# A hybrid decoder layer on one core: work moved across the borders of its stages, and masked queries left out of the score products

**Profiler page.** How to read it: one execution, slowest core, us unless ns; L and a number is a source line. 1 busy time by engine, 2 the same in 40 slices (tenths; PEclk the granted TensorE clock), 3 DMA queues, 4 the chain that set the end, 5 groups by cost and what they waited for, 6 DMA issues and landing times. The chain is left out here.

```text
span 2775.0 us, 37513 instructions
## 1 busy us (share of the span) xinstructions
PE 2554.7 (92%) x11978; PEld 2065.2 (74%) x11978; DVE 1489.5 (54%) x1860; ACT 1052.3 (38%) x1402; POOL 984.8 (35%) x562
## 2 busy tenths in 40 slices
PE   7999998999999999969999995999799849999995
PEld 5888876888888888847777764888588737777784
DVE  6379954442000000057777775775434488888894
ACT  6234311211111111137777672000121137887884
POOL 2211121111112211127777783433233134344453
PEclk9999999999999999969999997999899869999998
DMA  6233321111222222143333317776544259897883
GB/s 190 76 108 111 110 75 59 35 57 50 71 72 72 76 71 72 57 98 97 94 89 101 100 33 225 201 213 182 155 175 151 106 211 336 292 302 251 299 278 89
DMA packets 240178, 377.29 MB, mean 136 GB/s; under 512 B 23488, under 2 KB 140224, under 8 KB 231904
## 3 DMA queue, kind: packets, MB, share of 16 engines
q1 hardware_dynamic: 223168, 331.13, 36.5%
q0 software_dynamic: 13536, 41.96, 5.9%
q10 hardware_dynamic: 3392, 3.15, 0.5%
HBM read 315.15 MB, written 112.39 MB: 154 GB/s over the span
## 5 line engine op out<-in xcount | busy, mean ns | idle before, releaser
L363 PE MATMUL p_main<-hT_hi,p_w_hi 128*128 128x512 f32 x1504 | 596.3, 396 | 0.0
L363 PE MATMUL p_main<-hT_hi,p_w_lo 128*128 128x512 f32 x1504 | 586.6, 390 | 0.0
L363 PE MATMUL p_main<-hT_lo,p_w_hi 128*128 128x512 f32 x1504 | 586.2, 390 | 0.0
L98 POOL TENSOR_TENSOR p_w_hi<-p_w_raw,ones_col 128x1024 fp32r<-128x1024 f32 x49 | 94.9, 1937 | 904.1 <-PE p_main L363 710.5
L1031 POOL TENSOR_TENSOR at_p_lo<-at_probs,at_p_hi 128x1024 fp32r<-128x1024 f32 (+1 forms) x160 | 347.9, 2187 | 130.6 <-ACT at_p_hi L1204 130.4
L363 PEld LDWEIGHTS p_main<-hT_lo,p_w_hi 128*128 128x128 f32 x1504 | 283.1, 188 | 61.1 <-issue 3.9
L363 PEld LDWEIGHTS p_main<-hT_hi,p_w_hi 128*128 128x128 f32 x1504 | 283.0, 188 | 61.2 <-issue 3.9
L363 PEld LDWEIGHTS p_main<-hT_hi,p_w_lo 128*128 128x128 f32 x1504 | 282.8, 188 | 59.6
L916 DVE COPY p_gate_bias_now<-p_gate_bias 128x1 f32 (+1 forms) x24 | 3.6, 153 | 470.4 <-ACT p_arena L686 470.4
L1242 DVE TENSOR_REDUCE at_least<-at_a 128x1 f32<-128x512 f32 (+2 forms) x320 | 181.0, 604 | 114.2 <-PE at_a L1112 94.5
L2348 DVE TENSOR_TENSOR ex_in_lo<-ex_raw_in,ex_in_hi 128x1024 fp32r<-128x1024 f32 x184 | 216.9, 1222 | 44.8 <-ACT ex_in_hi L2277 44.6
(11 more groups left out here) (293 smaller groups left out, 5000.1 us busy)
## 6 DMA issues: line engine op xcount, KB each, us to landing
ex_raw_in<-in_w_dram SPq DMA_DIRECT2D x92, 1024.0 KB
ex_raw_out<-in_w_dram SPq DMA_DIRECT2D x46, 1024.0 KB
p_w_raw<-in_w_in_dram SPq DMA_DIRECT2D x49, 512.0 KB, 4.6
branch_gates<-p_arena SPq DMA_DIRECT2D x96, 256.0 KB, 2.1
me_gate<-branch_gates SPq DMA_DIRECT2D x32, 768.0 KB, 7.3
me_w_raw<-in_w_branch_dram SPq DMA_DIRECT2D x16, 768.0 KB, 9.7
me_y_lo<-branch_out SPq DMA_DIRECT2D x12, 1024.0 KB, 10.1
p_arena<-in_x_dram SPq DMA_DIRECT2D x16, 512.0 KB, 3.9
```

What stands on the lines that cost most here:

```text
L98: pool.tensor_tensor(hi[:, :, :], raw[:, :, :], ones_col[:, 0:1, None].broadcast_to([P, KD, P]), ALU.mult).then_inc(weights["split_hi"], 1)
L363: m = nc.tensor.matmul(main[c][:, :], w[b][:, k, :], h[:, k, cols], start=(n == 0), stop=(n == 3 * KD - 1))
```

**Timings so far.**

| what | value |
| --- | --- |
| TensorE (PE) busy over the span | 2554.7 us, 92% |
| VectorE (DVE), ScalarE (ACT), GpSimd (POOL) busy | 54%, 38%, 35% |
| PE busy in 1300 to 1600 us (attention) | 97.46, 97.80, 97.63 us of each 100 |
| ACT, DVE, POOL busy in 1300 to 1400 us | 71.24, 77.42, 77.58 us |
| PE busy in 1180 to 1220 us (projection to attention) | 14.69 us of 40, granted clock 0.50 from 1190 |
| PE busy in 1660 to 1690 us (attention to merge) | 4.25 us of 30 |
| PE busy in 1960 to 1980 us (merge to output projection) | 5.79 us of 20 |
| PE busy in 2200 to 2260 us (routing) | 22.62 us of 60 |
| one edge memset on DVE, four in a row | 1.76 us, issued about 2.2 us apart |
| twelve group masks in the routing, on DVE | three lots of 1.27 us |
| DVE from the end of the experts' reduction to the last row of the plan | 2240.4 to 2245.0 us |
| one rounding or subtraction of 128x1024 on POOL, ACT, DVE | 1.94, 1.06, 1.22 us |

**Computes.**

```python
def hybrid_mixer(h, ...):                       # x: 2048 rows of 1024, float32
    z = h @ w_in                                # q, k, v, forget gate, p, u, sv, gates
    ...
    y_a = forgetting_attention(q, k, v, log_f)  # 8 heads of 64
    y_b = multiscale_pool(p, w_pool, s_pool)
    y_c = spatial_gating(gelu(u, sv), g_sgu, w_sgu, b_sgu)
    merged = gates[0] * (y_a @ w_branch[0]) + gates[1] * (y_b @ w_branch[1]) + gates[2] * (y_c @ w_branch[2])
    return merged @ w_out

def forgetting_attention(q, k, v, log_f):
    ...
        s = q_block @ keys.T * scale + c[queries] - c[keys]
        s = where(query >= key, s, -inf)
        out = softmax(s) @ values

x = x + hybrid_mixer(rms_norm(x), ...)
h = rms_norm(x)                                 # then 32 experts in 4 groups
x = x + sum over the 2 chosen experts of gate * ((silu(h @ w1[e]) * (h @ w3[e])) @ w2[e])
```

**Patch.** These places change.

- `project`: the last small product of the pooling branch is issued after the first chunk of the next feature tile instead of right after the last pooling chunk.
- `attend`, start: the constant edge rows of head 0's buffers are set chunk by chunk, those of head 1 by GpSimd; the loads and PE wait for the first chunk's edges and two of the four frames.
- `attend`, scores: on the diagonal the tile u = 1 leaves out another 128 queries in its two score products and in its mask product, from the third step on.
- `attend`, end: during the last head the first chunk of branches 1 and 2 and the first two weight tiles of `merge` are loaded; those two pieces and the first weight tile are split into parts.
- The buffers for this live over both stages: attention's `q_a[0]`, `q_b[0]`, `k_a[0]`, `k_b[0]` are also the merge's first `y_hi` and `y_lo` of branches 1 and 2 (the last head uses the other set).
- `merge`: the branches go in the order 1, 2, 0, and the first loads in a new order.
- `project_out`: the first two tiles of the merged rows are split by ACT and DVE ahead of the weights, instead of by POOL.
- `route`: group masks in one operation instead of four; the table of experts is worked out with the blocks on the partitions (2 columns instead of 68) and turned into rows by four small products.
- `route`: the rows of the plan are set after the first four of 32 placing steps instead of before all.

```diff
@@ -459,7 +459,7 @@
                     chunk(T_P + k // NCH, T_P + k // NCH, k % NCH)
                 if k == 0:
                     head_sums(NCH - 1, QK_TILES * NCH - 1)
-                if k >= 1:
+                if 1 <= k < GROUPS * NCH:
                     pool_product(k - 1)
             def su_pair(g):
@@ -469,6 +469,8 @@
                         chunk(T_SU, t, s)
                     else:
                         chunk(T_SU + 1, t + 1, 0)
+                    if s == 0 and isinstance(g, int):
+                        pool_product(GROUPS * NCH - 1)
                     if s >= 1:
                         c = s - 1
                         pe.wait_ge(bank_free[c], t + 1)
...
+        early = [ahead["y_hi"][0], ahead["y_hi"][1], ahead["y_lo"][0], ahead["y_lo"][1]]
+        q_a, q_b, k_a, k_b = ([e, sb(n, [P, S], F32R)] for n, e in zip(("q_a1", "q_b1", "k_a1", "k_b1"), early))
...
+            pool.wait_ge(edges_set[0], 4 * NCH + 1)
+            pool.memset(k_a[1][HD:KA, :].bitcast(F32), 0.0).then_inc(edges_set[1], 1)
+            pool.wait_ge(edges_set[1], 1)
+            pool.memset(q_a[1][HD:KA, :].bitcast(F32), 0.0).then_inc(edges_set[1], 1)
+            pool.wait_ge(edges_set[1], 2)
+            pool.memset(q_a[1][HD:HD + 2, :].bitcast(F32), 1.0).then_inc(edges_set[1], 1)
+            pool.wait_ge(edges_set[1], 3)
+            pool.memset(k_a[1][ROW_M:KA, :].bitcast(F32), -1.0).then_inc(edges_set[1], 1)
+            pool.wait_ge(edges_set[1], 4)
+            pool.memset(v_one[1][:, :, 2 * HD:2 * HD + 1].bitcast(F32), 1.0).then_inc(edges_set[1], 1)
+            pool.wait_ge(edges_set[1], 5)
...
+            pool.wait_ge(ahead["w_loaded"][0], 16)
+            pool.tensor_tensor(ahead["w_hi"][0][:, :, :], ahead["raw"][0][:, :, :],
+                               ones_col[:, 0:1, None].broadcast_to([P, N_BR * BR_K, P]), ALU.mult).then_inc(ahead["w_split_hi"], 1)
+            pool.wait_ge(ahead["w_split_hi"], 1)
+            pool.tensor_tensor(ahead["w_lo"][0][:, :, :], ahead["raw"][0][:, :, :], ahead["w_hi"][0][:, :, :],
+                               ALU.subtract).then_inc(ahead["w_split"], 1)
...
-                    sp.wait_ge(edges_set[b], 4)
+                    sp.wait_ge(edges_set[b], 4 * c + 1 if h == 0 else 1)
...
+                if t == STEPS - PER_HEAD + 2:
+                    sp.wait_ge(scored, STEPS - PER_HEAD)
+                    for j in range(2):
+                        sp.dma_start(ahead["y_lo"][j][:, :].bitcast(F32).rearrange("p (k s) -> p k s", k=BR_K),
+                                     scratch["y"][ORDER[j]].rearrange("k p s -> p k s")[:, :, 0:CH]).then_inc(ahead["y_loaded"][j], 16)
+                    w_view = w_branch.rearrange("o b (k p) n -> p (o b k) n", p=P)
+                    for b in range(2):
+                        sp.dma_start(ahead["raw"][b][:, :, :], w_view[:, :, b * P:(b + 1) * P]).then_inc(ahead["w_loaded"][b], 16)
...
+                    if h == 0:
+                        pe.wait_ge(edges_set[0], 4 * (i // TPC + 1))
...
+                if t == 0:
+                    pe.wait_ge(frames_set, 4)
...
                 diag = kt >= 4 * c
                 for u in range(2):
+                    first = left + (u * P if diag and t >= 2 else 0)
                     keys = slice((kt + u) * P, (kt + u + 1) * P)
-                    queries = slice(c * CH + left, (c + 1) * CH)
-                    nc.tensor.matmul(st_ps[t % 2][:, u, left:CH], k_a[b][0:KA, keys], q_a[b][0:KA, queries], start=True, stop=False)
-                    m = nc.tensor.matmul(st_ps[t % 2][:, u, left:CH], k_b[b][:, keys], q_b[b][:, queries], start=False, stop=not diag)
+                    queries = slice(c * CH + first, (c + 1) * CH)
+                    nc.tensor.matmul(st_ps[t % 2][:, u, first:CH], k_a[b][0:KA, keys], q_a[b][0:KA, queries], start=True, stop=False)
+                    m = nc.tensor.matmul(st_ps[t % 2][:, u, first:CH], k_b[b][:, keys], q_b[b][:, queries], start=False, stop=not diag)
                     if diag:
-                        reach = (u + 1) * P
-                        m = nc.tensor.matmul(st_ps[t % 2][:, u, left:left + reach], ident_r[:, :], wide[:, 2 * P - reach:2 * P], start=False, stop=True)
+                        reach = (u + 1) * P - (first - left)
+                        m = nc.tensor.matmul(st_ps[t % 2][:, u, first:first + reach], ident_r[:, :], wide[:, 2 * P - reach:2 * P], start=False, stop=True)
                 m.then_inc(scored, 1)
...
+                if t == 0:
+                    pe.wait_ge(edges_set[0], 4 * NCH + 1)
...
-            pe.wait_ge(frames_set, 4)
-            pe.wait_ge(edges_set[0], 5)
+            pe.wait_ge(frames_set, 2)
...
+                if t == STEPS:
+                    for j in range(2):
+                        act.wait_ge(ahead["y_loaded"][j], 16)
+                        nc.scalar.copy(ahead["y_hi"][j][:, :], ahead["y_lo"][j][:, :].bitcast(F32)).then_inc(ahead["y_high"], 1)
...
-            for b in range(2):
-                dve.memset(q_a[b][HD:KA, :].bitcast(F32), 0.0).then_inc(edges_set[b], 1)
-                dve.memset(k_a[b][HD:KA, :].bitcast(F32), 0.0).then_inc(edges_set[b], 1)
-                if b == 0:
+            def edges(c):
+                cols = slice(c * CH, (c + 1) * CH)
+                dve.memset(k_a[0][HD:KA, cols].bitcast(F32), 0.0).then_inc(edges_set[0], 1)
+                dve.memset(q_a[0][HD:KA, cols].bitcast(F32), 0.0).then_inc(edges_set[0], 1)
+                dve.wait_ge(edges_set[0], 4 * c + 2)
+                dve.memset(q_a[0][HD:HD + 2, cols].bitcast(F32), 1.0).then_inc(edges_set[0], 1)
+                dve.memset(k_a[0][ROW_M:KA, cols].bitcast(F32), -1.0).then_inc(edges_set[0], 1)
+            edges(0)
+            dve.tensor_copy(ident_r[:, :], ident[:, :]).then_inc(frames_set, 1)
+            dve.wait_ge(consts, 4)
+            dve.tensor_copy(mask[:, :], mask_f[:, :]).then_inc(frames_set, 1)
+            edges(1)
+            def rest_of_frames(step):
+                if step == 0:
                     dve.memset(least_r[:, :, :].bitcast(F32), 0.0).then_inc(frames_set, 1)
-                dve.wait_ge(edges_set[b], 2)
-                dve.memset(q_a[b][HD:HD + 2, :].bitcast(F32), 1.0).then_inc(edges_set[b], 1)
-                dve.memset(k_a[b][ROW_M:KA, :].bitcast(F32), -1.0).then_inc(edges_set[b], 1)
-                dve.memset(v_one[b][:, :, 2 * HD:2 * HD + 1].bitcast(F32), 1.0).then_inc(edges_set[b], 1)
-                if b == 0:
-                    dve.tensor_copy(ident_r[:, :], ident[:, :]).then_inc(frames_set, 1)
-                    dve.wait_ge(consts, 4)
-                    dve.tensor_copy(mask[:, :], mask_f[:, :]).then_inc(frames_set, 1)
+                    edges(2)
+                if step == 1:
+                    edges(3)
+                if step == 2:
+                    dve.memset(v_one[0][:, :, 2 * HD:2 * HD + 1].bitcast(F32), 1.0).then_inc(edges_set[0], 1)
                     dve.tensor_copy(wide[:, :], wide_f[:, :]).then_inc(frames_set, 1)
...
+                rest_of_frames(t + LEAD)
...
+                    if n == CHUNKS - 1 and t == last_step(n) + 7:
+                        for j in range(2):
+                            dve.wait_ge(ahead["y_high"], j + 1)
+                            dve.tensor_tensor(ahead["y_lo"][j][:, :], ahead["y_lo"][j][:, :].bitcast(F32), ahead["y_hi"][j][:, :],
+                                              ALU.subtract).then_inc(ahead["y_low"], 1)
...
+ORDER = (1, 2, 0)
...
+        y_hi, y_lo = y_tiles("y_hi"), y_tiles("y_lo")
...
-            load_step_gates(1, 1, 1, 0)
+            load_w(0, 2, 0)
+            load_y(1, 0)
             load_step_gates(2, 0, 0, 1)
-            load_y(2, 0)
+            load_w(0, 3, 1)
+            load_y(2, 1)
             load_step_gates(3, 1, 1, 1)
-            load_w(0, 2, 0)
-            load_w(0, 3, 1)
             store_step(0, 0, 0, 0)
             store_step(1, 1, 1, 0)
-            load_y(2, 1)
+            load_y(2, 2)
             store_step(2, 0, 0, 1)
             load_gates(0, 2, 0)
             store_step(3, 1, 1, 1)
             load_gates(0, 2, 1)
-            load_y(2, 2)
+            load_y(2, 0)
             def features(half, i, last):
                 for u in range(2):
...
@@ -1441,27 +1511,27 @@
                 for n in range(4):
                     u, c = n % 2, n // 2
-                    for b in range(N_BR):
-                        if b == 0:
+                    for j, b in enumerate(ORDER):
+                        if j == 0:
                             pe.wait_ge(w_split, u + 1)
                         if n >= 2:
-                            pe.wait_ge(gated, (n - 2) * N_BR + b + 1)
-                        pe.wait_ge(y_low, c * N_BR + b + 1)
-                        products(c, u, u * N_BR + b, b)
+                            pe.wait_ge(gated, (n - 2) * N_BR + j + 1)
+                        pe.wait_ge(y_low, c * N_BR + j + 1)
```

(108 more changed lines are left out.)

58 lines of the change are left out of this document (24 added, 34 removed).

**Outcome.** Faster: a run takes 1.4% less time than it did.

The changed kernel takes 2735.11 us (median of 4 runs, 2729.02 to 2738.28) against 2772.2 us before (4 runs): ratio 0.9864, 95% interval 0.9838 to 0.989, so 37 us less. The profiled execution has a span of 2734.3 us against 2775.0 us, 40.7 us less. The forecast was 2727 us (44.5 us less), range 2714 to 2741.

The account below looks back on a forecast made before the run. TensorE, busy 92% of the span, was taken to bound the kernel. The terms 10.5 + 12 + 8 + 5.5 + 6.5 + 2 sum to 44.5 us, from 2772 to 2727 us, range 2714 to 2741 us.

Parts of the forecast that it names:

- Attention to merge: TensorE's 25.2 us wait before the merge: some 15 us of attention tail stay, loading and splitting go; 12 us gained.
- Projection to attention: The 16.2 us wait before attention: shorter memsets, reductions no longer held up (about 5 us more), part comes back; 8 us gained.
- Pooling product: Its longest wait, 6.9 us in the projection, is now covered by a chunk of products; 5.5 us gained.
- Routing: Comparison, reduction and most small operations nearly vanish, merged masks save 1.3 us, setting the plan costs 2.3; 6.5 us gained.
- Output projection: At its start ACT and DVE split faster than POOL, but the weights queue behind; 2 us gained.
- Narrower scores: Attention's diagonal: three products in 62 steps each lose 128 columns worth 0.06 us, 11 us, counted as 10.5.
- a danger for the last head's copies: Early loads and splits delay these copies, merge starves for chunk 1 at half clock: 2785 us; slower had chance 0.02.

**Why the prediction was right, and where it missed.**

The forecast was 44.5 us less, 2727 us; measured were 37 us by the times and 40.7 us between the two profiled executions, the one before lying 4.6 us above its kernel's median. The main cause of the outcome is idle time of TensorE taken away at the borders of stages; the largest single piece is between attention and merge. With the early loads and splits taken out again, TensorE waited 25.9 us ahead of the merge instead of 13.5. The first product of the merge came 11.6 us later, and 6.9 us later when both were run again; the whole kernel took 2741.6 us instead of 2735.1, and 2739.8 instead of 2731.3. The other pieces were not taken out one by one. They are read from start times, stage by stage, and stand in four profiles with the change against four without it.

- Attention to merge, forecast 12 us of a wait of 25.2: 11.7. The amount is right, the parts are not. The prediction put the tail of the attention (row sums, reciprocals, last store) at some 15 us, which would leave only 10. In the kernel before the tail is 11.7 us, so nearly 14 us of the 25.4 from the last product of the attention to the merge were loads and splits, and they went but for 0.2. 1.8 us came back: the tail is 13.5 us in both profiles of the changed kernel, as VectorE does the early subtractions ahead of the last reciprocals, which begin 6.6 us after the last product instead of 4.8. The wait that is left ends with the attention's block.
- Projection to attention, forecast 8 us, from shorter memsets ahead of the first sweep and about 5 us more where the reductions had been held up: 7.3 up to the first score product (13.6 less the 6.3 gained before). The wait for the first loaded rows fell by 6.7 us (16.2 to 9.5). The 5 us more did not come: one wait of 5.3 us for a reduction became two of 2.7, behind the memsets of the other chunks.
- Pooling product, forecast 5.5 us: 6.3 at the end of the projection; its waits fell from 10.9 to 5.5 us, the rest is of the size by which this stage differs between runs (its last product starts at 1173.1 to 1175.8 us in four profiles with this change).
- Routing, forecast 6.5 us: 6.2 (5.4 to 6.5 between any two profiles). VectorE's chain is 7.3 us shorter, from 48.3 to 41.0; 1.1 us is lost again between its end and the first product of an expert (13.4 us instead of 12.3).
- Output projection, forecast 2 us: 2.3 over its start (1.2 lost until the first product, 3.5 won back; TensorE's wait of 2.1 us for a low part by POOL is gone).
- Not forecast: 2.5 us inside the merge, where TensorE's waits fell from 6.4 us to 3.7, and 1.6 us in the body of the output projection at a granted clock of 0.99 instead of 0.98. Of the first about 1 us is steady: the merge takes 268.5 to 269.0 us in the four profiles with the new order, and 269.7, 269.8, 270.1 and 271.4 in the four with the old one. The second is of the size by which that stage differs between runs (201.7 to 203.3 against 203.5 to 204.7 us).
- Narrower scores, forecast 10.5 us: **the step that failed**. With them alone the kernel gained 4.7 us in the attention, and in the joined change 2.6 us.

On the diagonal the scores of a key tile are two products and a small mask product. The step read: "128 columns cost 0.06 us, also at the short end", taken from two starts 0.06 us apart, of a product of 128 columns and the next. The price was of the wrong row. That mask product was cheap because its own weights came in under the 256 columns ahead of it; the row behind it took 0.18 us instead of 0.12, since its weights had only 0.06 us to hide under. Together they are 0.24 us, two times 0.12, and the sum could have been read before the run. What the runs put in its place: in a row of products with 128 weight columns each takes at least about 0.11 us. From 512 to 384 columns a score product gains its full 0.06 us. What the mask product in these steps gains, 0.06 us, is lost again by the product behind it (one of 384 columns grew from 0.18 to 0.23 us). In the steps of 256 queries the three products that went to 128 columns gain 0.04 us together. Only the 512-query steps made narrower gave 0.50 us a head, all of them 0.62; with 64 weights in one of the 128-column products, the distance behind it fell from 0.11 to 0.07 us. So a pair of diagonal steps gains 2 x 0.06 + 0.04 = 0.16 us; 31 pairs make 5 us, and 4.7 were measured. The Trainium skill, page "TensorE: Matmul & The Clock Gate", section "LDWEIGHTS (loading the stationary operand)", puts the time of a weight load in ns at its columns divided by 1.2, which as an estimate is 107 ns for 128 and 53 ns for 64. By that rule, the trace agrees for 128 weights, with 0.11 us between such products; with 64 it shows 0.06 to 0.07 us behind them, which the 0.06 us of their 128 columns account for already.

The second part of the miss is 2.1 us in the last head. The prediction had named the early loads as a danger for the last head's copies, among the ways to a slower kernel, but put no price on it in its sum. It came through the issuing of transfers: behind the early loads a small store took 4.92 us to issue instead of 0.51, the row sums' load behind it was late, VectorE stood at the reciprocal for 3.25 us and TensorE behind it. Without the early loads the last head took 47.8 us instead of 49.9.

So 44.5 less 5.8 (price of narrow products) less 2.1 (last head) is 36.6, and 4.1 us that were not forecast make it 40.7; the other five terms were off by 0.2 us together. That this comes near the forecast is partly luck: misses of 5.8 and 2.1 us stand against 4.1 us that were not counted, of which about 3 are of the size by which these stages differ between runs. By the times it is 37 us, 7 less than forecast, and 2735 us still lies inside the range of 2714 to 2741.

**What to carry to other kernels.**

Price a narrower product by the sum of two or three starts around it, in a place that already looks as the change will leave it, and ask which weights come in under which columns: below 256 columns with 128 weights there was next to nothing left to win (0.04 us for three products). Idle time at a border of stages can be forecast from the list of waits within a microsecond or so, but take the tail of the old stage from its own rows (here 11.7 us, guessed as 15), and ask what the work moved into that tail delays. Here the subtractions for the merge stood ahead of the last reciprocals on VectorE, and the tail was 1.8 us longer; whether the other order wins that back was not run. Loads that are moved ahead are issued by an engine that also issues small, urgent transfers; look at what is issued behind them.

**What the runs showed of the hardware.**

- The recorded start of a matmul does not wait for its weights: with half the weights the distance behind the product fell (0.11 to 0.07 us), not the one ahead; and behind a product that held TensorE for only 0.06 us the next one, of 256 columns, took 0.18 us instead of 0.12.
- Issuing can take long. Behind 3584 KB of loads (4 transfers, the last two 4.70 us to issue) a store of 128 KB took 4.92 us to issue on SyncE, and 0.51 us without them.
- The experts' stage took 467.8 to 476.2 us over eight profiles without a change in its code. Read in pieces of 8 us the granted clock is 1.00 nearly everywhere, with a few of 0.58 to 0.99 at places that differ from run to run. Why it falls there isn't settled.
